# x loaded in pairs of k-tiles by halves of the tokens, the first weights unit whole, norm's weights as four rows

**Profiler page.** The page is one execution under the profiler, slowest core; times in us unless marked ns, Lnnn a source line. Parts: engine busy times, 40 slices in busy tenths (PEclk is TensorE's granted clock), DMA queues, the critical chain, the costliest instruction groups (busy, mean ns, idle before and its releaser), DMA issues.

```text
span 481.8 us, 6678 instructions; the slowest of 8 cores (481.1 to 481.8 us)
## 1 busy us (share of the span) xinstructions
PE 473.6 (98%) x2488; PEld 401.1 (83%) x2488; DVE 337.4 (70%) x556; ACT 302.0 (63%) x485; POOL 56.2 (12%) x39
## 2 busy tenths in 40 slices
PE   8999999999999999999999999999999999999995
PEld 7787899888898888888898888888888787788884
DVE  2589899739645665679344464678776897787895
ACT  3787788734363445553436695876667966758773
POOL 0000000052920000097700000000000000000000
PEclk9999999999999999999999999999999999999999
DMA  6983255000310005000247654635746779545581
GB/s 167 238 261 90 88 175 174 2 1 0 130 46 1 0 1 174 2 0 1 88 133 254 182 187 164 222 127 205 250 136 239 221 228 277 197 164 181 174 288 62
DMA packets 21362, 66.64 MB, mean 138 GB/s; under 512 B 4051, under 2 KB 4435, under 8 KB 20947
## 3 DMA queue, kind: packets, MB, share of 16 engines
q1 hardware_dynamic: 21331, 66.23, 43.5%
HBM read 65.69 MB, written 0.52 MB: 137 GB/s over the span
## 4 chain that ended last, share of the span: by engine, by line
PE 96%; DMA 2%; DVE 1%; ACT 1%; SPq 0%; issue 0%; DVEq 0%; ACTq 0%
PE Z L453 18%; PE Z L455 17%; PE Z L454 17%; PE S L431 5%; PE Z L474 3%; PE Z L475 3%; PE Z L476 3%; PE S L617 3%; PE S L629 2%; DMA x_raw<-in_x 2%; PE Z L583 2%; PE Z L584 2%; PE Z L582 2%; PE S L773 1%; PE S L789 1%; PE S L539 1%
## 5 line engine op out<-in xcount | busy, mean ns | idle before, releaser
L1383 DVE TENSOR_TENSOR w_lo<-w_raw,w_hi 128x1024 fp32r<-128x1024 f32 x107 | 127.6, 1229 | 34.4 <-ACT w_hi L911 34.2
L911 ACT ACTIVATE w_hi<-w_raw 128x1024 fp32r<-128x1024 f32 x107 | 108.5, 1055 | 21.0 <-DMA w_raw<-in_a_in 10.2
L453 PE MATMUL Z<-w_hi,XS 128*128 128x512 f32 x192 | 78.0, 406 | 0.0
L455 PE MATMUL Z<-w_hi,XS 128*128 128x512 f32 x192 | 75.0, 391 | 0.0
L454 PE MATMUL Z<-w_lo,XS 128*128 128x512 f32 x192 | 74.9, 390 | 0.0
L2006 POOL TENSOR_TENSOR E<-E,T 128x512 f32<-128x512 f32 x14 | 23.9, 1710 | 180.0 <-ACT E L1030 179.5
L455 PEld LDWEIGHTS Z<-w_hi,XS 128*128 128x128 f32 x192 | 36.0, 188 | 7.7
L454 PEld LDWEIGHTS Z<-w_lo,XS 128*128 128x128 f32 x192 | 36.2, 189 | 6.3
L453 PEld LDWEIGHTS Z<-w_hi,XS 128*128 128x128 f32 x192 | 36.2, 188 | 6.3
L453 PE MATMUL Z<-w_hi,MHI 128*128 128x512 f32 x64 | 27.8, 434 | 0.0
L1512 DVE TENSOR_TENSOR E<-CW 128x512 f32<-128x512 f32 x28 | 26.9, 1000 | 0.0
(11 more groups left out here) (306 smaller groups left out, 1070.5 us busy)
## 6 DMA issues: line engine op xcount, KB each, us to landing
w_raw<-in_a_in SPq DMA_DIRECT2D x39, 512.0 KB, 4.0
w_raw<-in_b_in SPq DMA_DIRECT2D x24, 512.0 KB, 4.5
w_raw<-in_mem_kv SPq DMA_DIRECT2D x16, 512.0 KB, 4.6
w_raw<-in_a_out SPq DMA_DIRECT2D x12, 512.0 KB, 4.6
w_raw<-in_b_out SPq DMA_DIRECT2D x12, 512.0 KB, 5.0
x_raw<-in_x SPq DMA_DIRECT2D x7, 512.0 KB, 15.0
w_raw<-in_kv SPq DMA_DIRECT2D x4, 512.0 KB, 4.3
MT<-in_memt SPq DMA_DIRECT2D x1, 1024.0 KB, 6.0
```

Of the source, the lines that this page charges most:

```text
L453: mm(bank(j), hi(k), wh, start=(n == 0), stop=False)
L455: ins = mm(bank(j), lo(k), wh, start=False, stop=end)
L911: A(w_hi[slot(u)][:, :, :], w_raw[slot(u)][:, :, :], ACT.Copy).then_inc(s_w_hi, 1)
L1383: TT(w_lo[slot(u)][:, :, :], w_raw[slot(u)][:, :, :], w_hi[slot(u)][:, :, :].bitcast(F32), ALU.subtract)\
```

**Starting point.**

| | before |
|---|---|
| time, median of 2 runs | 484.19 us (484.10 to 484.29) |
| the profiled execution: its own time / its span | 483.66 us / 481.8 us (cores 481.1 to 481.8) |
| TensorE busy (PE) | 473.6 us, 98% |
| weight loads (PEld) | 401.1 us, 83% |
| VectorE (DVE) / ScalarE (ACT) / GpSimd (POOL) | 337.4 / 302.0 / 56.2 us |
| granted TensorE clock, mean of each core | 0.997 to 1.000 |

**Task.**

```python
def rms_norm(x, g):
    xf = x.astype(jnp.float32)
    y = xf * lax.rsqrt(jnp.mean(xf * xf, axis=-1, keepdims=True) + NORM_EPS)
    return (y * g.astype(jnp.float32)).astype(x.dtype)
...
xn = rms_norm(h, pre_norm_g[layer])
mem_n = rms_norm(mem, mem_norm_g[layer])
z = jnp.einsum('bsd,de->bse', xn, a_w_in[layer])
q_pre, f_pre, i_in, g_main, mq, g_mem = split_cols(z, A_IN_SPLITS)
o_main = hgrn2_mixer(q_pre, f_pre, i_in, lb_all[layer], a_out_norm_g[layer])
```

**Change tried.** x comes as eight transfers of 512 KB, each one pair of k-tiles for one half of the tokens, instead of one k-tile for all tokens; the first unit of weights comes whole, second in the queue. `pre` is fetched by ScalarE's queue as four rows of 2 KB on partitions 0, 32, 64 and 96 of a zeroed tile, turned by VectorE in 32x32 blocks and copied to `pre_col`. The splits and the matmuls of k-tiles 0 to 4 go by halves of the tokens inside a pair (0 and 1; 2 and 3; 4 alone); the number of matmuls is the same. The first unit is released behind its last matmul of k-tiles 0 and 1. The dummies are fourteen at once and two when the first part of x is rounded.

```diff
@@ -54,8 +54,7 @@
 WIDER = FIRST_EXTRA + EXTRA
 ROUND = (3, 4, 5, 0, 1, 2, 6, 7)
 WARM = 14
-WARM_PRE = 2
-WARM_X = 4
+WARM_X = 2
 SEGMENTS = ((slice(0, 2), 0, HALF),)
 BANKS = 4
 HEAD_MAJOR = 5
@@ -193,12 +192,14 @@
         xlo = [XS[:, half, 1] for half in range(2)]
         A1 = XA + 64
         R = at("R", A1, [P, SEQ])
+        pre_rows = at("pre_rows", A1 + 4, [P, 32 * 2 * KB])
+        pre_turned = at("pre_turned", A1 + 6, [P, 2 * KB, 32])
         FE0, FE1 = at("FE0", A1 + 4, [P, SEQ]), at("FE1", A1 + 8, [P, SEQ])
         CP = at("CP", A1 + 16, [P, PAST + 1])
         KP = [at("KP0", A1 + 19.25, [P, PAST]), at("KP1", A1 + 22.25, [P, PAST])]
         E2 = [at(f"E2_{i}", A1 + 4 + 4 * i, [P, 2, 4, P]) for i in range(3)]
         A2 = A1 + 25.25
-        x_raw = at("x_raw", A2, [P, KB, SEQ])
+        x_raw = at("x_raw", A2, [P, KB // 2, 2, 2, HALF])
         KDT = at("KDT", A2, [P, 4, PB, P])
         VP = at("VP", A2 + 12, [P, PB, HALF])
         VW = at("VW", A2 + 24, [P, 2, D])
@@ -346,6 +347,10 @@
             elif before(u) >= 0:
                 eng.wait_ge(*unit_freed[before(u)])
 
+        def x_part(k, half):
+
+            return 4 * (k // 2) + 2 * half + k % 2
+
         def bank(j):
             return Z[:, j % BANKS, :]
 
@@ -511,51 +516,61 @@
 
             pe.wait_ge(s_set, 1)
             warm(WARM)
-            pe.wait_ge(s_pre, 16)
-            warm(WARM_PRE)
-            pe.wait_ge(s_xhi_half, 1)
+            pe.wait_ge(s_xhi, 1)
             warm(WARM_X)
 
             for name in (("f", 0, 0), ("f", 0, 1), ("f", 1, 0), ("f", 1, 1)):
                 begin(name)
-            w0 = [(w_hi[0][:, 0, h * P:(h + 1) * P], w_lo[0][:, 0, h * P:(h + 1) * P]) for h in range(4)]
-            pe.wait_ge(s_w_hi_half, 1)
-            for half, high, low in ((0, s_xhi_half, s_xlo_half), (1, s_xhi, s_xlo)):
-                pe.wait_ge(high, 1)
-                for h in range(4):
-                    mm(f_bank(h, half), w0[h][0], xhi[half][:, 0, :], start=True, stop=False)
-                pe.wait_ge(low, 1)
-                for h in range(4):
-                    mm(f_bank(h, half), w0[h][0], xlo[half][:, 0, :], start=False, stop=False)
-                pe.wait_ge(s_w_lo_half, 1)
-                for h in range(4):
-                    mm(f_bank(h, half), w0[h][1], xhi[half][:, 0, :], start=False, stop=False)
-
-            def head_part(h, k):
+
+            def first_w(h, k):
+                return w_hi[0][:, k, h * P:(h + 1) * P], w_lo[0][:, k, h * P:(h + 1) * P]
+
+            for half in range(2):
+                for k in range(2):
+                    if half == 0:
+                        pe.wait_ge(*((s_w_hi, 1) if k else (s_w_hi_half, 1)))
+                    pe.wait_ge(s_xhi, x_part(k, half) + 1)
+                    for h in range(4):
+                        mm(f_bank(h, half), first_w(h, k)[0], xhi[half][:, k, :], start=(k == 0), stop=False)
+                    pe.wait_ge(s_xlo, x_part(k, half) + 1)
+                    for h in range(4):
+                        mm(f_bank(h, half), first_w(h, k)[0], xlo[half][:, k, :], start=False, stop=False)
+                    if half == 0:
+                        pe.wait_ge(*((s_w_lo, 1) if k else (s_w_lo_half, 1)))
+                    for h in range(4):
+                        ins = mm(f_bank(h, half), first_w(h, k)[1], xhi[half][:, k, :], start=False, stop=False)
+            release(UNIT["f0"], ins)
+
+            def head_part(h, k, half):
 
                 u = UNIT["f0"] + k // 2
                 wh, wl = w_hi[slot(u)][:, k % 2, h * P:(h + 1) * P], w_lo[slot(u)][:, k % 2, h * P:(h + 1) * P]
-                for half in range(2):
-                    mm(f_bank(h, half), wh, xhi[half][:, k, :], start=False, stop=False)
-                    mm(f_bank(h, half), wh, xlo[half][:, k, :], start=False, stop=False)
-                    ins = mm(f_bank(h, half), wl, xhi[half][:, k, :], start=False, stop=(k == KB - 1))
-                    if k == KB - 1:
-                        ins.then_inc(s_head if h < 2 else s_job, 1)
+                mm(f_bank(h, half), wh, xhi[half][:, k, :], start=False, stop=False)
+                mm(f_bank(h, half), wh, xlo[half][:, k, :], start=False, stop=False)
+                ins = mm(f_bank(h, half), wl, xhi[half][:, k, :], start=False, stop=(k == KB - 1))
+                if k == KB - 1:
+                    ins.then_inc(s_head if h < 2 else s_job, 1)
                 return ins
 
-            for k in range(1, HEAD_MAJOR):
-                split(pe, UNIT["f0"] + k // 2)
-                pe.wait_ge(s_xlo, k + 1)
+            split(pe, UNIT["f0"] + 1)
+            for half in range(2):
+                for k in range(2, 4):
+                    pe.wait_ge(s_xlo, x_part(k, half) + 1)
+                    for h in range(4):
+                        ins = head_part(h, k, half)
+            release(UNIT["f0"] + 1, ins)
+            split(pe, UNIT["f0"] + 2)
+            for half in range(2):
+                pe.wait_ge(s_xlo, x_part(4, half) + 1)
                 for h in range(4):
-                    ins = head_part(h, k)
-                if k % 2:
-                    release(UNIT["f0"] + k // 2, ins)
+                    head_part(h, 4, half)
             for h in range(4):
                 for k in range(HEAD_MAJOR, KB):
                     if h == 0:
                         split(pe, UNIT["f0"] + k // 2)
-                        pe.wait_ge(s_xlo, k + 1)
-                    ins = head_part(h, k)
+                        pe.wait_ge(s_xlo, x_part(k, 1) + 1)
+                    for half in range(2):
+                        ins = head_part(h, k, half)
                     if (h, k) == (1, 5):
                         sums()
                     if (h, k) == (3, 5):
@@ -847,21 +862,16 @@
                 src, i = UNITS[u]
                 sp.dma_start(w_raw[slot(u)][:, :, :], t[src][i]).then_inc(s_w_in[slot(u)], 16)
 
-            def load_x(k):
-                sp.dma_start(x_raw[:, k, :].rearrange("p (a n) -> p a n", a=2),
-                             t["x0"][:, k // 2, :, k % 2, :].rearrange("a p n -> p a n")).then_inc(s_x_in[k], 16)
-
-            src, i = UNITS[0]
-            sp.dma_start(x_raw[:, 0, 0:HALF], t["x0"][0, 0, :, 0, :]).then_inc(s_x_first, 16)
-            sp.dma_start(pre_col[:, :, :], t["pre"]).then_inc(s_pre, 16)
-            sp.dma_start(w_raw[0][:, 0, :], t[src][i][:, 0, :]).then_inc(s_w_first, 16)
-            sp.dma_start(x_raw[:, 0, HALF:], t["x0"][1, 0, :, 0, :]).then_inc(s_x_in[0], 16)
-            load_x(1)
-            sp.dma_start(w_raw[0][:, 1, :], t[src][i][:, 1, :]).then_inc(s_w_in[0], 16)
+            def load_x(p, half):
+                sp.dma_start(x_raw[:, p, half], t["x0"][half, p]).then_inc(s_x_in[2 * p + half], 16)
+
+            load_x(0, 0)
+            load(0)
+            load_x(0, 1)
             for p in range(1, 4):
-                load_x(2 * p)
                 load(p)
-                load_x(2 * p + 1)
+                load_x(p, 0)
+                load_x(p, 1)
 ...
@@ -922,30 +932,34 @@
                 side_taken(act, ("ss", half))
                 A(r, r, ACT.Exp, scale=-0.5).then_inc(s_r, 1)
 
-            def x_high(k, first=0):
-                act.wait_ge(s_x_in[k], 16)
-                if not first:
-                    A(xhi[0][:, k, :], x_raw[:, k, 0:HALF], ACT.Copy, scale=pre_col[:, 0, k:k + 1])
-                A(xhi[1][:, k, 0:OWN], x_raw[:, k, HALF:HALF + OWN], ACT.Copy, scale=pre_col[:, 0, k:k + 1])
-                A(xhi[1][:, k, OWN:][:, ::-1], x_raw[:, k, HALF + OWN:], ACT.Copy, scale=pre_col[:, 0, k:k + 1]).then_inc(s_xhi, 1)
+            def x_high(k, half):
+                p = k // 2
+                act.wait_ge(s_x_in[2 * p + half], 16)
+                if half == 0:
+                    A(xhi[0][:, k, :], x_raw[:, p, 0, k % 2, :], ACT.Copy, scale=pre_col[:, 0, k:k + 1]).then_inc(s_xhi, 1)
+                    return
+                A(xhi[1][:, k, 0:OWN], x_raw[:, p, 1, k % 2, 0:OWN], ACT.Copy, scale=pre_col[:, 0, k:k + 1])
+                A(xhi[1][:, k, OWN:][:, ::-1], x_raw[:, p, 1, k % 2, OWN:], ACT.Copy, scale=pre_col[:, 0, k:k + 1]).then_inc(s_xhi, 1)
 
             def x_square(p):
-                A(SQ[:, p], x_raw[:, 2 * p:2 * p + 2, :], ACT.Square).then_inc(s_xsq, 1)
-
+                A(SQ[:, p], x_raw[:, p], ACT.Square).then_inc(s_xsq, 1)
+
+            act.wait_ge(s_pre_zero, 1)
+            act.dma_start(pre_rows[0:P:32, :], t["pre"].rearrange("(q j) l k -> q (j l k)", q=4)).then_inc(s_pre_rows, 16)
             nc.scalar.preload_act_table_set("natural_log_exp_and_others")
-            act.wait_ge(s_pre, 16)
-            act.wait_ge(s_x_first, 16)
-            A(XS[:, 0, 0, 0, :], x_raw[:, 0, 0:HALF], ACT.Copy, scale=pre_col[:, 0, 0:1]).then_inc(s_xhi_half, 1)
-            act.wait_ge(s_w_first, 16)
+            act.wait_ge(s_pre, 1)
+            x_high(0, 0)
+            act.wait_ge(s_w_in[0], 16)
```

(70 more changed lines are left out.)

**Predicted.** TensorE, busy 98% of the span, was taken to bound the kernel. 484.19 + 0.76 (later first matmul) - 0.45 (closed hole) = 484.5 us, lowered to 484.3 as some of the 0.76 may not be needed; range 483.3 to 486.0.

**After the run.** Slower: a run takes 0.85% more time than it did.

| | before | after |
|---|---|---|
| time, median | 484.48 us (10 runs) | 488.57 us (11 runs) |
| ratio, 95% interval | | 1.0085 (1.007 to 1.010) |
| the profiled execution: its own time / its span | 483.66 / 481.8 us | 488.26 / 486.5 us |
| spans of the eight cores | 481.1 to 481.8 us | 484.3 to 486.5 us |
| first weighted matmul, by core | 7.87 to 9.39 us | 11.23 to 13.32 us |

The kernel became 4.1 us slower, 0.85%.

A forecast was written before the change was run, and what follows sets the result against it.

The forecast's parts named there:

- TensorE bounds the kernel, so the change acts only through the first weighted matmul and holes close behind.: Whole kernel: TensorE busy 98% of the span; only the first weighted matmul's start and holes soon behind it count.
- The new turn of norm's weights on VectorE ends long before.: Start of kernel: VectorE's turn of norm's weights finishes long before the first weighted matmul; no size given.
- The first matmul starts at 10.15 us, 0.76 later than before, since 1 MB stands ahead of it.: First weighted matmul: 1,024 KB arrive by 9.5 us, rounding takes 0.65, so start moves from 9.39 to 10.15 us.
- the old rate: Start of kernel: transfer rates traced before, 72 GB/s over 6 us and 194 over 4, used to time the new transfers.
- The hole of 0.45 us behind k-tile 0 goes.: Behind k-tile 0's 24 matmuls: the wait for the second half unit's low part disappears, saving 0.45 us.
- The break may throw TensorE back to half speed for all 24 matmuls of k-tile 0: 5.5 us more, 489.8 us, as the strongest way to the other side.: First 24 matmuls: after a break of some 3 us they take double, 5.5 us more, 489.8 us; no separate chance.

**Why the prediction was wrong.**

It said 484.3 us, 483.3 to 486.0, and 0.98 for within 2%; the kernel took 488.57 us. Within 2% holds, the range does not.

**The main cause is that norm's weights arrive late.** They are 8 KB, fetched as four rows through ScalarE's queue. Each core issued them at 1.58 us and could use them for the turn on VectorE at 8.4 to 10.4 us. In the kernel before they came as columns, second in SyncE's queue, and had let ScalarE start by 3.8 to 4.7 us. Put alone into the kernel before, the fetch as rows takes it from 484.34 to 488.30 us. With the old column fetch and enough dummy matmuls to keep TensorE busy (22 at the start instead of 14), the rest of the change takes 483.35 against 483.66 us. The reason for the lateness is what SyncE had issued ahead of the rows. In the changed kernel that is two transfers, 1.05 MB, and on every core the first of the four rows began to move only when 1.07 to 1.30 MB had moved. With SyncE held after its first transfer (0.52 MB), the same instruction had its first row move after 0.42 to 0.52 MB and landed by 4.5 to 5.7 us. Why the second queue is not served sooner stays open, and so does whether rows issued ahead of SyncE's transfers, or as the second in SyncE's queue, would come early: no run has them so.

Step by step:

- *TensorE bounds the kernel, so the change acts only through the first weighted matmul and holes close behind.* Right, if the speed of the first matmuls is counted with it: the 48th weighted matmul started 2.8 to 5.5 us later than before, core by core, and the spans are longer by the same to within 0.4 us.
- *"The new turn of norm's weights on VectorE ends long before."* This is the step that failed. It names the turn, which is short (1.03 us, with 0.17 for the copy), and gives its input no arrival time at all: it takes for granted that 8 KB in another queue pass the 1 MB that SyncE issued first. The turn began at 8.4 to 10.4 us and the first weighted matmul at 11.2 to 13.3, 11.8 on the mean of the cores, where the forecast had 10.15. The Trainium skill's page "DMA: Bandwidth & Descriptors" says, under "Queues, rings and completion order", that each DMA engine takes turns, packet by packet, between the queues that it has work for. If the rows had been there to be served from 1.58 us on, they would have landed early by that; this case's traces show their first packet 3.9 to 6.2 us after the issue, with 1.07 to 1.30 MB moved. The same section says that a transfer's signal lands only after every earlier write of that DMA engine, across its queues. No run here tests this, and it can have only the smaller part: VectorE was let go 0.5 to 1.0 us after the last row's own packet had started.
- *The first matmul starts at 10.15 us, 0.76 later than before, since 1 MB stands ahead of it.* Mis-sized in the safe direction, and hidden in the changed kernel. With norm's weights by columns and TensorE kept busy it started at 8.5 to 9.4 us, 9.0 on the mean of the cores where it had been 8.7: 0.3 later. The forecast carried the old rate, 72 GB/s over the first 6 us on core 0, over to other transfers; that core moved 162 GB/s in the changed kernel. The columns had no part in the old rate, as the forecast supposed: with rows in their place and nothing else changed, core 0 moved 66 GB/s. In the traces they are 128 packets of 64 bytes, not 32.
- *The hole of 0.45 us behind k-tile 0 goes.* Right: with columns and a busy TensorE the matmuls follow each other without a wait. From the first weighted matmul to the 48th it took 10.8 us on the mean of the cores, where it had been 11.5, so the closed holes were worth 0.7 us. With the start 0.3 later this makes the new order of x and weights worth 0.4 us at the 48th matmul, and the ratio of the times is 0.9992 (0.9983 to 1.0001), not to be told from nothing.
- *The break may throw TensorE back to half speed for all 24 matmuls of k-tile 0: 5.5 us more, 489.8 us, as the strongest way to the other side.* The clock did fall, and the forecast had left it out of its sum; its size was some 1.5 us, not 5.5. That 489.8 lies near the measured 488.57 is chance, as some 3 of the 4.1 us are the late rows, which this way did not have. The granted clock was 0.50 behind breaks of 3.3 to 5.7 us, and on the slowest core it was back at full after six weighted matmuls, not twenty-four. With 32 dummies at the start instead of 14 it stayed at 1.00 and the kernel took 486.81 us. The Trainium skill's page "TensorE: Matmul & The Clock Gate" says, in its part on the HAM clock gate, that the throttled state is the default and that activity lifts it. The traces agree behind the break: matmuls 0.43 us apart at a granted clock of 0.50, then 0.23 apart at 1.00. At the start of the kernel the dummies' pace fits it too (0.215 us each, later 0.124), though the rows give a granted clock of 1.00 there.

The sum as measured, from ratios times 484 us: the new order of x and weights -0.4 us (0.9992), the late rows at full clock +3.0 (1.0053 less 0.9992), the fallen clock +1.5 (1.0085 less 1.0053): together +4.1. The late rows fit the starts of the first weighted matmul: 11.7 us with 32 dummies, 9.0 with columns and a busy TensorE, means of the eight cores. The second and third term are differences of small ratios and uncertain by about a microsecond each; at the 48th weighted matmul the traces give 2.7 and 1.5 us, on the mean of the cores.

**What to carry to other kernels.**

In this kernel the size of a transfer said little about when it landed; what another queue had issued ahead of it said more. A small operand that gates the first work came in time right behind the first transfer, in the queue of the bulk; when it is moved to another queue, the row to look for is its arrival, not the time of what is done with it. And dummies that are to keep TensorE's clock do it surely when they last until the last operand is there on the slowest core: where they end earlier, a late arrival can be paid twice, as a wait and as matmuls at half rate.

**What the runs showed of the hardware that was not expected.**

- 8 KB through ScalarE's queue took 6.8 to 8.8 us with two 512 KB transfers of SyncE issued ahead of it and more behind, and 2.9 to 4.1 us with one 512 KB transfer ahead and none behind. Its first packet moved when 1.07 to 1.30 MB had gone in the one case (1.05 MB issued ahead), and 0.42 to 0.52 MB in the other (0.52 MB ahead). With the rows put into the kernel before it was 0.46 to 0.81 MB, again with 0.52 MB issued ahead.
- TensorE's clock does not answer to the length of a break alone: in one profiled execution, with the columns and 14 dummies, it fell on two cores behind 2.2 and 2.5 us and stayed at full on a third behind 2.82 us. Which cores lose it differs from one execution of that kernel to the next, and the slowest of eight sets the time: two cores out of eight cost the whole kernel 1 us.
- The first 6 us moved 70 to 96 GB/s on the eight cores before (packets of 2 KB, and the columns), 60 to 119 with the columns taken out of it, 126 to 182 in the changed kernel (packets of 4 KB, no columns), and 118 to 206 with the columns put back into it. So the columns have no share in it that shows. The new form of the transfers doubles the rate; whether by the longer packets or by the larger transfers no run tells apart.
